# Later loads, squares moved to another stage, and a finer last output block in a four-layer trunk on eight cores

### What does this kernel compute?

```
mixer A (layers 0, 2): u, v, z = split(h @ w_in)
    v = rmsnorm(v)                       # over the 2048 channels
    mixed = tril(w_s[g]) @ v + b_s[g]    # in chunks of 128 tokens, 8 channel groups
    y = u * mixed * silu(z)
mixer B (layers 1, 3): B, C, xs, z = split(h @ w_in)
    y = B * causal_conv3(C * xs) * silu(z)
```

### Which lines change?

It has three parts, and a fourth that comes with them.

- Loads: wsb (the mixing matrices and bias) and the x pieces 4 to 7 (the second half) are issued at the place (3, 0) instead of (0, 7), and wait for the fourth weight tile, which is in slot 0.
- Squares: the 16 squares of the second half move from the places (1, t) and (2, t) to the units ("u", 2, 0) to ("u", 9, 1), one per unit; the two make_rstd from (3, 3) to ("u", 11, 0).
- The tail: the last 256 tokens are two blocks of 128. What finishes a token block is popped after output blocks 3 to 7 of the next, instead of from block 1 on.
- Keys stand for 128 tokens (KG) instead of 256. The `after=` keys in the program's head are not rewritten, so ("x", 0, 1) is now part of x piece 0, and ("x", 0, 2) and ("x", 0, 3) are parts of piece 1.

```diff
+KG = 128
+PPP = T // KG
...
         def pcs(t0, n):
-            return range(t0 // PC, (t0 + n + PC - 1) // PC)
+            return range(t0 // KG, (t0 + n + KG - 1) // KG)
...
-        def output_y(q, k0, k1):
+        def output_y(t0, n, k0, k1):
+            for q in range(t0 // PC, (t0 + n + PC - 1) // PC):
+                a = max(t0, q * PC)
+                m = min(t0 + n, (q + 1) * PC) - a
...
-        def load_wsb(la):
-            P.add("sp", lambda e, la=la: e.dma_start(out=wsb[:, :], in_=wsb_d[la]), writes=(("wsb",), ("wsTm",)), dsem=("wsb",))
+        def load_wsb(la, after=()):
+            P.add("sp", lambda e, la=la: e.dma_start(out=wsb[:, :], in_=wsb_d[la]), reads=tuple(after), writes=(("wsb",), ("wsTm",)), dsem=("wsb",))
...
         def out_proj_last(base, p):
...
-            for bi, (t0, n) in enumerate(((0, TB), (TB, PC), (TB + PC, PC))):
+            for bi, (t0, n) in enumerate(((0, TB), (TB, PC), (TB + PC, PC // 2), (TB + PC + PC // 2, PC // 2))):
...
-                        if finish and (dp > 0 or dd > 0):
+                        if finish and 2 * dp + dd > 2:
                             finish.pop(0)()
...
         def second_norm(hooks):
-            hooks[(0, 7)] = [lambda: load_wsb(0), lambda: [input_x(q) for q in range(PPP, NPC)]]
-            at = [(1, t) for t in range(NTC)] + [(2, t) for t in range(NTC)]
+            w3 = wk(3 % NSLOT)
+            hooks[(3, 0)] = [lambda: load_wsb(0, after=w3), lambda: [input_x(q, after=w3) for q in range(NPC // NPASS, NPC)]]
             todo = [(tb, k) for tb in range(NTB) for k in range(KD)]
-            for place, (tb, k) in zip(at, todo):
-                hooks[place] = [lambda tb=tb, k=k: sum_sq(T + tb * TB, TB, k)]
-            hooks[(3, 3)] = [lambda: make_rstd(T, TB), lambda: make_rstd(T + TB, TB)]
+            for i, (tb, k) in enumerate(todo):
+                hooks[("u", 2 + i // 2, i % 2)] = [lambda tb=tb, k=k: sum_sq(T + tb * TB, TB, k)]
+            hooks[("u", 11, 0)] = [lambda: make_rstd(T, TB), lambda: make_rstd(T + TB, TB)]
```

More of the change, by code:

```diff
@@ L24 @@
 NPC = SEQ // PC
-PPP = T // PC
+KG = 128
+PPP = T // KG
 KD = D // 128
@@ L225, in input_x @@
             P.add("sp", lambda e, q=q: e.dma_start(out=x_sb[:, :, q * PC:(q + 1) * PC], in_=x_d[:, q, :, :]),
-                  reads=tuple(after), writes=tuple(("x", k, q) for k in range(KD)), dsem=("ld", q))
-        def output_y(q, k0, k1):
-            P.add("sp", lambda e, q=q, k0=k0, k1=k1: e.dma_start(out=out_d[:, q, k0:k1, :], in_=x_sb[:, k0:k1, q * PC:(q + 1) * PC]),
-                  reads=tuple(("x", k, q) for k in range(k0, k1)), writes=(("out", q, k0),), dsem=("st", q, k0))
-        def load_wsb(la):
-            P.add("sp", lambda e, la=la: e.dma_start(out=wsb[:, :], in_=wsb_d[la]), writes=(("wsb",), ("wsTm",)), dsem=("wsb",))
+                  reads=tuple(after), writes=tuple(("x", k, i) for k in range(KD) for i in pcs(q * PC, PC)), dsem=("ld", q))
+        def output_y(t0, n, k0, k1):
+            for q in range(t0 // PC, (t0 + n + PC - 1) // PC):
+                a = max(t0, q * PC)
+                m = min(t0 + n, (q + 1) * PC) - a
+                P.add("sp", lambda e, q=q, a=a, m=m: e.dma_start(out=out_d[:, q, k0:k1, a - q * PC:a - q * PC + m], in_=x_sb[:, k0:k1, a:a + m]),
+                      reads=tuple(r for k in range(k0, k1) for r in xk(k, a, m)), writes=(("out", a, k0),), dsem=("st", a, k0))
+        def load_wsb(la, after=()):
+            P.add("sp", lambda e, la=la: e.dma_start(out=wsb[:, :], in_=wsb_d[la]), reads=tuple(after), writes=(("wsb",), ("wsTm",)), dsem=("wsb",))
             ws_ap = wsb[:, 0:1024].rearrange("p (g t) -> p g t", g=8)
@@ L237, in load_wsb, with acck @@
                   reads=(("cst",), ("wsb",)), writes=(("wsTm",),))
+        def acck(a, o, n):
+            return tuple(("acc", a, i) for i in pcs(o, n))
         def sum_sq(t0, n, k):
@@ L243, in sum_sq @@
                 P.add("act", lambda e: e.activation(out=acc[a][:, o:o + n].bitcast(F32R), in_=x_sb[:, k, t0:t0 + n], func=AF.Square),
-                      reads=xk(k, t0, n), writes=(("acc", a, o // PC), ("acc", a, (o + n - 1) // PC)))
+                      reads=xk(k, t0, n), writes=acck(a, o, n))
                 return
@@ L249, in sum_sq @@
                   reads=xk(k, t0, n), writes=(("sq", i),))
-            ks = (("acc", a, o // PC), ("acc", a, (o + n - 1) // PC))
+            ks = acck(a, o, n)
             P.add("dve", lambda e: e.tensor_tensor(out=acc[a][:, o:o + n].bitcast(F32R), in0=acc[a][:, o:o + n], in1=sq[i][:, 0:n], op=ALU.add),
@@ L268, in make_rstd @@
             P.add("pe", lambda e: e.matmul(banks[b][:, 0:n], lhsT=ones_f[:, :].bitcast(F32R), rhs=acc[a][:, o:o + n].bitcast(F32R), start=True, stop=True),
-                  reads=(("acc", a, o // PC), ("acc", a, (o + n - 1) // PC), ("ones",)), writes=(("bank", b),))
+                  reads=acck(a, o, n) + (("ones",),), writes=(("bank", b),))
             rstd_from(b, t0, n)
@@ L279, in first_norm @@
                 P.add("act", lambda e, k0=k0: e.activation(out=sv[:, k0:k0 + 4, :], in_=x_sb[:, k0:k0 + 4, t0:t0 + PC], func=AF.Square),
-                      reads=tuple(("x", k, q) for k in range(k0, k0 + 4)), writes=(("sqb", q % 2, k0),) + kk)
+                      reads=tuple(("x", k, i) for k in range(k0, k0 + 4) for i in pcs(t0, PC)), writes=(("sqb", q % 2, k0),) + kk)
                 for k in range(k0, k0 + 4):
@@ L339, in fin @@
                             scale_out(k, g0, n)
-                        for q in pcs(g0, n):
-                            output_y(q, k0, k0 + 2)
+                        output_y(g0, n, k0, k0 + 2)
                     finish.append(fin)
@@ L516, in build_program @@
                                 if k % 4 == 3:
-                                    hl.append(lambda k=k, g0=g0: [output_y(q, k - 3, k + 1) for q in pcs(g0, TB)])
+                                    hl.append(lambda k=k, g0=g0: output_y(g0, TB, k - 3, k + 1))
                                 hooks[("b", 1 + n // 2, n % 2)] = hl
```

### What did one profiled run look like?

How to read it: one execution, slowest core, us unless ns; L and a number is a source line. 1 busy time by engine, 2 the same in 40 slices (tenths; PEclk the granted TensorE clock), 3 DMA queues, 4 the chain that set the end, 5 groups by cost and what they waited for, 6 DMA issues and landing times.

```text
span 2084.8 us, 27852 instructions; the slowest of 8 cores (2083.1 to 2084.8 us)
## 1 busy us (share of the span) xinstructions
PE 2041.3 (98%) x9907; PEld 947.8 (45%) x9907; DVE 1040.7 (50%) x1520; ACT 640.9 (31%) x1383; POOL 84.7 (4%) x164
## 2 busy tenths in 40 slices
PE   5999999999999999999999999999999999999997
PEld 1444444444444444444444444444444444444445
DVE  2266504664554555554614663166545546465545
ACT  4811163113333214333163114511132332332322
POOL 0000000000000000000000000000000000000000
PEclk9999999999999999999999999999999999999999
DMA  9545445455445544554454455453444455456452
GB/s 225 101 64 79 72 72 80 68 94 79 71 74 81 81 73 70 81 80 72 72 81 77 66 81 74 69 81 63 80 76 73 75 81 81 66 117 122 79 84 82
DMA packets 40504, 171.82 MB, mean 82 GB/s; under 512 B 3120, under 2 KB 19632, under 8 KB 23728
## 3 DMA queue, kind: packets, MB, share of 16 engines
q0 software_dynamic: 23040, 151.01, 46.0%
q1 hardware_dynamic: 17328, 19.03, 2.9%
HBM read 312.63 MB, written 8.39 MB: 154 GB/s over the span
## 4 chain that ended last, share of the span: by engine, by line
PE 96%; ACT 2%; issue 1%; DVE 1%; DMA 0%; DVEq 0%; ACTq 0%
PE bank L435 42%; PE bank L396 21%; PE bank L307 20%; PE bank L357 11%; PE bank L401 1%; DVE x_sb L298 0%; ACT y_sb L279 0%; DMA x_sb<-x 0%; ACT rstd L259 0%; PE bank L282 0%; ACT L259 0%; ACT sq L248 0%; DVE x_sb L309 0%; PE bank L268 0%; ACT rstd L261 0%
## 5 line engine op out<-in xcount | busy, mean ns | idle before, releaser
L435 PE MATMUL bank<-hT,wslot 128*128 128x512 bf16 x4096 | 886.7, 379 | 4.9 <-ACT tm L442 4.4
L435 PEld LDWEIGHTS bank<-hT,wslot 128*128 128x128 bf16 x4096 | 399.8, 98 | 490.2 <-issue 9.7
L396 PE MATMUL bank<-hT,wslot 128*128 128x512 bf16 x2048 | 462.9, 379 | 0.0
L307 PE MATMUL bank<-y_sb,wslot 128*128 128x512 bf16 (+1 forms) x2080 | 431.9, 370 | 0.0
L307 PEld LDWEIGHTS bank<-y_sb,wslot 128*128 128x128 bf16 x2080 | 204.0, 98 | 225.1 <-issue 0.2
L396 PEld LDWEIGHTS bank<-hT,wslot 128*128 128x128 bf16 x2048 | 195.1, 98 | 212.5
L357 PE MATMUL bank<-wslot,hT 128*128 128x512 bf16 x1024 | 229.1, 385 | 1.9 <-DVE hT L291 1.8
L444 DVE TENSOR_TENSOR wx<-bank,tm 128x512 f32<-128x512 f32 x128 | 88.5, 691 | 246.4 <-PE bank L435 207.6
L404 ACT ACTIVATE tsz<-bank 128x512 f32<-128x512 f32 x128 | 76.6, 598 | 379.1 <-PE bank L396 379.1
L248 ACT ACTIVATE sq<-x_sb 128x512 f32<-128x512 f32 (+1 forms) x133 | 80.9, 608 | 318.1 <-DVE x_sb L309 318.1
L442 ACT ACTIVATE tm<-bank 128x512 f32<-128x512 f32 x128 | 76.4, 597 | 311.6 <-PE bank L435 311.6
(11 more groups left out here) (41 smaller groups left out, 843.0 us busy)
## 6 DMA issues: line engine op xcount, KB each, us to landing
wslot<-wt POOLq DMA_DIRECT2D x127, 1024.0 KB, 9.9
wslot<-wt POOLq DMA_DIRECT2D x32, 512.0 KB, 9.0
x_sb<-x SPq DMA_DIRECT2D x8, 1024.0 KB, 16.0
out<-x_sb SPq DMA_DIRECT2D x8, 512.0 KB, 3.8
out<-x_sb SPq DMA_DIRECT2D x16, 256.0 KB, 2.4
wsb_sb<-wsb SPq DMA_DIRECT2D x2, 1024.0 KB, 13.2
v_sb<-wt POOLq DMA_DIRECT2D x1, 1024.0 KB, 15.3
cst_sb<-cst SPq DMA_DIRECT2D x1, 148.0 KB, 9.2
```

Of the source, the lines that this page charges most:

```text
L307: P.add("pe", lambda e, k=k: e.matmul(banks[b][:, 0:n], lhsT=W[:, dd, k, :], rhs=y_sb[:, k, t0:t0 + n], start=(k == 0), stop=(k == KI - 1) ...
L396: P.add("pe", lambda e, bk=bk, W=W, jj=jj, m=m, k=k, t0=t0: e.matmul(banks[bk][:, :], lhsT=W[:, jj, m, k, :], rhs=hT[:, k, t0:t0 + TB], st ...
L435: P.add("pe", lambda e, bk=bk, W=W, m=m, k=k, t0=t0: e.matmul(banks[bk][:, :], lhsT=W[:, m, k, :], rhs=hT[:, k, t0:t0 + TB], start=(k == 0 ...
```

### What were the times without the change?

| | before |
|---|---|
| median of 3 runs | 2086.62 us (2086.55 to 2087.13) |
| the profiled execution | 2086.36 us, span 2084.8 us on core 3, the slowest |
| spans of the 8 cores | 2083.1 to 2084.8 us |
| PE busy | 2041.3 us, 98% of the span |
| DVE busy | 1040.7 us, 50% |
| ACT busy | 640.9 us, 31% |
| loads of half a weight tile, issue to landing | 9.0 us in the median |
| granted clock of PE | 0.994 to 0.997, mean over the cores' spans |

### Faster or slower?

The edit hardly moved the run time (+0.46%).

The changed kernel took 2096.76 us (median of 5 runs, 2096.01 to 2096.88), against 2086.76 for the kernel before in the same comparison: a ratio of 1.0046, 95% interval 1.0032 to 1.0061. It is 10 us slower. 2096.0 was forecast.

What follows compares the result with a forecast made beforehand. The prediction took TensorE (PE), busy 98% of the span, as the bound. Its terms 2.4 + 2.1 + 3.3 + 1.0 + 0.8 = 9.6 on 2086.4 gave 2096.0 us, range 2089.5 to 2100.0.

Steps and rivals of the forecast that it cites:

- Loads and keys: 0: In the head, PE waits for none of the moved loads, so later loads and finer keys change nothing: 0.
- Squares out of the v stage: 0: While the other half's squares run, PE is already fully busy, so removing them gains at most some tenths of a us.
- Adds ahead of wx: +2.4: In the u,z stage, an add on DVE delays wx by 0.61 us at four group changes: +2.4 us.
- The rstd pair: +2.1: In unit (11, 0), two ACT table loads and the chain behind them make PE wait 2.1 us.
- The tail: +3.3: In the tail, DVE's pace with 128-token blocks and later scales costs a net +3.3 us on the profiled core.
- Core 0 is last: +1.0: At the end, core 0 becomes last instead of core 3, as the fallen clock no longer costs: +1.0 us.
- The clock after the new wait: +0.8: After the new 2.1 us wait of PE, half of a clock fall costing about 1.5 us: +0.8 us.
- the faster one: Tail set by PE and wx step with slack, because DVE is less serial: 2080.7 us, chance 0.05.
- The rival with no change: Tail at its low end, only the u,z stage's costs paid: +3.6, 2090.0 us, chance 0.13.
- The rival with late weight tiles: In the head, moved loads delay the fifth weight tile some 5 us past its need: 2101 us, chance 0.10.

Runs made afterwards that it cites:

- The late adds: Against the kernel before: finer keys, blocks of 128, later finish, each add into acc written after the next block's add into x; 2082.65 us, ratio 0.9982.

### Why was the prediction right?

It was right in the mechanism of the parts that carry the sum. That the sum comes within 0.8 us of the median is partly luck: one step failed, another was half of what came, and two small growths were not in it.

1. *Loads and keys: 0.* Measured 0, by the keys alone and by the loads put back. The issue of x took 17.5 us and not 28, but the last x was waited for until 96.64 and not 92; the first square needed it at 111.28.
2. *Squares out of the v stage: 0.* At its shortest the stage is 77.20 us and was 77.68, 0.5 less, by the matmuls with ones that left it. The step said that these cost PE the same in both places, and counted them in neither; the u,z stage's growth is therefore 5.2 where the steps give 4.5.
3. *Adds ahead of wx: +2.4.* The step at a group grew by 0.61 (4.37 against 3.76), four times. Taking the adds from the edge gave 2.1 back.
4. *The rstd pair: +2.1.* The wait was 2.14 us. DVE's multiply came 6.57 us after the pair's start (181.47 to 188.04), to the hundredth what the sum of rows gave.
5. *The tail: +3.3.* On the profiled core of before it is 74.7 - 71.3 = 3.4. The step of 128 tokens was taken as 0.99 on a straight line and is 1.00; the stretch behind the last L258 was to be 6.4 and is 6.65. Counted from the first matmul of the last output projection, the last L258 starts 4.6 us later than the last L251 of before; 4.8 was forecast. The late adds show that it is the serial step and not a count of operations.
6. *Core 0 is last: +1.0.* This step failed. In the execution of before, core 0 began its v stage at 16.87 and needed 78.47 us for it; in that of the changed kernel 16.43 and 77.66. Over all profiles here, a core starts between 14.9 and 17.0 us, and which one is late differs from run to run. The v stage goes with the clock in the head: between 16 and 52 us the mean granted clock was 0.76 on cores 0 and 2 of before (v stages of 78.47 and 79.08 us), 0.86 and 0.91 on cores 3 and 7 (77.74 and 77.68), and 0.91 on core 0 of the changed kernel. It was no property of core 0. That core 3 of before had lost 1.6 us to its clock in the tail was read rightly, and such a loss is indeed gone (all cores 74.7).
7. *The clock after the new wait: +0.8.* It was 1.7 us on three of eight cores, among them the last. Half a fall was counted for the one that matters, and a whole one came. So steps 6 and 7 gave 1.8 together, and the profile 1.7 less the 0.2 of a better start and v stage. That they agree is luck.

Not in the sum were the pair's matmuls (0.7, step 2) and the middle (0.3).

The rivals: the faster one needed a DVE step under 0.89 us, and it was 1.00. Its way out was open all the same, but to another order and not to this one: with the add written one block later DVE holds PE hardly at all, and the kernel of before gains 4.1 us with blocks of 128 and 5.3 with those of 256. The rival with no change needed the tail at its low end, and the tail grew by 3.3. The Trainium skill's 81 ns for a weight load with its matmul at 128 columns (TensorE: Matmul & The Clock Gate, Back-to-back issue gap) is not what this trace has over a long run: 64 of them took 3.74 us, 58 ns each. With the page's 81, PE's work in the late-adds tail of 128 would by an estimate have been 256 x 23 ns = 5.9 us longer than it was. The rival with late weight tiles didn't come about: PE never waits for wslot.

Left open: the middle grew by 0.3 to 0.4 us in every kernel that has the squares in the u,z stage with an add ahead of each wx and the pair in (11, 0), by 0.27 with the adds moved, by 0.65 with the pair moved, but not when both had moved. There are two places. One is the u,z stage of pass 1 of layer 0 (118.6 us instead of 118.27), whenever the adds stand ahead of wx; the other is the longer wait in layer 1 shown above, when one of the two had moved. The instructions there are those of before. For the first place, core 3 of the changed kernel:

```profile
341.80 0.60 ACT L410 ACTIVATE tsz<-bank 128x512 f32<-128x512 f32 x1 [3.35 <-DVE y_sb L421]
...
347.11 0.38 PE L407 MATMUL bank<-wx,v_sb 128*128 128x128 bf16 x4 [0.28 <-DVE wx L387]
```

There a Silu starts 0.28 us later in its unit than before, the DVE work behind it follows, and PE waits at the next group, the place without slack. What holds the Silu up, and what makes the other wait longer, was not tried.

### What carries over to other kernels?

Before work is moved to an idle-looking engine, look for the operation that has no slack there: here one wx in four units, which a DVE busy share of 62% in the stage (94 to 210 us, before) does not show. An operation costs where it stands in the order, not by its duration; the same adds cost nothing that shows on other units. And when a stage is set by a chain that goes from one engine to another and back for each block, finer blocks lengthen it: 1.37 us for 256 tokens became 2 x 1.00. First take the engine out of the wait (write its dependent step one block later), then ask for the size; here that gave 5.3 us with the blocks of before, and the finer block was a loss of 5.6 us without it and no gain with it.

### What did the runs show of the hardware beyond what was expected?

- Behind a PE wait of 2.1 to 2.4 us two to five of eight cores lost 1.4 to 1.7 us in the stage, and on the four looked at the granted clock of a stretch of 3 us fell to between 0.55 and 0.71; on core 3 of the changed kernel, which lost nothing, it stayed at 1.00. Behind waits of 0.5 us no core lost any. In all four profiles with such a wait the slowest core was one that had lost it.
- A DVE or ACT operation on 128 x 128 f32 values follows the line through 512 and 256 columns closely: 0.28 us for the add into x (0.69, 0.42), 0.31 for the square (0.63, 0.42).
- Five transfers of 1 MB, issued from 20 us or from 62 us on beside the weight tiles, made no difference to PE: the u,z stage is 123.47 us both with and without the move, where the clock held.
